# Norm sums of a three-mixer network: an accumulator bank for the first norms, and six of eight tiles added on VectorE

**Profiler page.** How to read it: one execution, slowest core, us unless ns; L and a number is a source line. 1 busy time by engine, 2 the same in 40 slices (tenths; PEclk the granted TensorE clock), 3 DMA queues, 4 the chain that set the end, 5 groups by cost and what they waited for, 6 DMA issues and landing times.

```text
span 3099.9 us, 40034 instructions
## 1 busy us (share of the span) xinstructions
PE 2673.2 (86%) x16578; PEld 1760.5 (57%) x16578; DVE 1430.1 (46%) x2218; ACT 958.7 (31%) x1535; POOL 74.4 (2%) x60
## 2 busy tenths in 40 slices
PE   6969979999989896899997996757784988899997
PEld 5758768888778553444444444544443456444443
DVE  4773525541254455265313553454444333387732
ACT  3322222222222443222222332114543234243321
POOL 0620000000000000000000000000000000000000
PEclk9975788999979755899997995758896999899998
DMA  3100001222212100022221210000001223022221
GB/s 136 69 1 28 29 28 71 94 110 82 82 64 82 55 1 1 28 82 109 109 82 55 109 70 27 1 15 1 30 1 55 82 82 109 28 82 109 92 93 46
DMA packets 27732, 188.10 MB, mean 61 GB/s; under 512 B 3072, under 2 KB 3584, under 8 KB 6048
## 3 DMA queue, kind: packets, MB, share of 16 engines
q1 hardware_dynamic: 27072, 183.77, 16.2%
q10 hardware_dynamic: 480, 1.79, 0.2%
HBM read 183.45 MB, written 2.10 MB: 60 GB/s over the span
## 4 chain that ended last, share of the span: by engine, by line
PE 77%; DVE 13%; ACT 5%; issue 2%; DMA 1%; DVEq 0%; ACTq 0%; POOL 0%; SPq 0%; POOLq 0%
PE ps L428 36%; PE ps L425 20%; PE ps L534 4%; PE ps L1002 1%; PE ps L1348 1%; DVE wsp L409 1%; PE ps L549 1%; ACT wsp L398 1%; DVE wk L618 1%; PE ps L990 1%; DVE wk L2436 1%; PE ps L1370 1%; PE ps L839 1%; DMA raw_w<-slabs 1%; DVE h L621 1%
## 5 line engine op out<-in xcount | busy, mean ns | idle before, releaser
L428 PE MATMUL ps<-hn,wsp 128*128 128x512 f16 x3120 | 693.8, 386 | 28.9 <-DVEq L226 10.3
L409 DVE SCALAR_TENSOR_TENSOR wsp<-raw_w,wsp 128x2048 f16<-128x2048 f32 (+1 forms) x176 | 389.4, 2213 | 473.2 <-ACT wsp L398 462.5
L428 PEld LDWEIGHTS ps<-hn,wsp 128*128 128x128 f16 x3120 | 309.1, 99 | 410.5 <-issue 35.0
L428 PE MATMUL ps<-big,wsp 128*128 128x512 f16 (+2 forms) x2304 | 469.1, 365 | 5.0 <-DVE wk L2064 2.8
L425 PE MATMUL ps<-hn,wsp 128*128 128x264 f16 x3552 | 414.6, 280 | 13.3 <-DVE hn L378 7.8
L425 PEld LDWEIGHTS ps<-hn,wsp 128*128 128x128 f16 x3552 | 352.4, 99 | 74.3 <-issue 14.4
L398 ACT ACTIVATE wsp<-raw_w 128x2048 f16<-128x2048 f32 (+1 forms) x176 | 325.0, 1846 | 168.1 <-PE ps L425 66.4
L428 PEld LDWEIGHTS ps<-big,wsp 128*128 128x128 f16 (+1 forms) x2304 | 231.7, 101 | 232.6 <-issue 6.4
L534 PE MATMUL ps<-cst,wk 128*128 128x2 f32 (+1 forms) x1064 | 155.4, 279 | 101.4 <-DVEq L226 46.7
L425 PE MATMUL ps<-big,wsp 128*128 128x264 f16 x1920 | 220.8, 278 | 0.1
L534 PEld LDWEIGHTS ps<-cst,wk 128*128 128x128 f32 (+1 forms) x1064 | 155.1, 241 | 112.0 <-DVEq L226 47.5
(11 more groups left out here) (349 smaller groups left out, 2704.2 us busy)
## 6 DMA issues: line engine op xcount, KB each, us to landing
raw_w<-slabs SPq DMA_DIRECT2D x166, 1024.0 KB, 5.2
raw_w<-slabs SPq DMA_DIRECT2D x8, 384.0 KB, 5.2
h<-xin SPq DMA_DIRECT2D x1, 2112.0 KB, 8.1
out<-hn SPq DMA_DIRECT2D x8, 256.0 KB, 2.8
big<-memx ACTq DMA_DIRECT2D x1, 1024.0 KB, 4.9
cst<-consts SPq DMA_DIRECT2D x1, 995.5 KB, 9.6
sml<-small SPq DMA_DIRECT2D x1, 768.0 KB, 11.7
wk<-ropes ACTq DMA_DIRECT2D x1, 528.0 KB, 3.6
```

The source lines that it names most:

```text
L409: L.fin(L.eng.scalar_tensor_tensor(wsp[:, n % NW, 1, lo:hi], raw_w[:, q % 2, 0:hi - lo], WSCALE, wsp[:, n % NW, 0, lo:hi], ALU.mult, ALU.s ...
L428: return L.eng.matmul(ps[:rows, b, 0:T], lhsT, rhs, start=start, stop=stop)
```

**Starting point.**

| quantity | value |
|---|---|
| median time of 3 runs | 3124.55 us (3105.73 to 3124.89) |
| profiled execution, its own time | 3101.67 us |
| its span in the trace | 3099.9 us |
| TensorE matmuls (PE) busy | 2673.2 us, 86% of the span |
| TensorE weight loads (PEld) busy | 1760.5 us, 57% |
| VectorE (DVE) busy | 1430.1 us, 46% |
| ScalarE (ACT) busy | 958.7 us, 31% |
| chain that ended last: PE / DVE / ACT | 77% / 13% / 5% |
| the sums of the norms (L534, PE), busy | 155.4 us in 1064 passes |
| mean granted TensorE clock, share of full speed | 0.856 |

**Reference program.**

```python
def rmsnorm(t, g, eps=RMS_EPS):
    tf = t.astype(jnp.float32)
    tf = tf * lax.rsqrt(jnp.mean(tf * tf, axis=-1, keepdims=True) + eps)
    return (tf * g.astype(jnp.float32)).astype(t.dtype)

# first two blocks (mixer: RWKV with pooling, then differential attention)
    hn = rmsnorm(h, g[0])
    m = mixer(hn, ...)
    h = h + rmsnorm(m, g[1])                        # second norm: of a product
    f = sq_relu_mlp(rmsnorm(h, g[2]), w1, w2)       # first norm: of the sum
    h = h + rmsnorm(f, g[3])                        # second norm

# third block
    u = rmsnorm_2(x, norm_mix_w) @ w_in
    x = x + concat(ssd(u), mla(u)) @ w_out
    x = x + memory_attention(rmsnorm_2(x, norm_memx_w), rmsnorm_2(mem, norm_mem_w), ...)
    x = x + conv_ffn(rmsnorm_2(x, norm_ffn_w), ...)
    return rmsnorm_2(x, norm_final_w)
```

**Modification.** The sums of the four first norms that follow a residual addition (`var1` to `var4`) go into a rotating accumulator instead of bank 6. For the seven norms of a product's output (or of the sum behind it, in the third block), VectorE adds the squares of tiles 0 to 5 in the buffer `rs`, and TensorE sums three tiles: `rs` and the squares of tiles 6 and 7. ScalarE's next squares wait for the spread of the norm before, where they waited for its sums.

```diff
-        def sums_pe(L, cnt, done, nt, T, upto):
+        def sums_pe(L, cnt, done, nt, T, upto, name=None):

             while done["j"] < upto:
                 j = done["j"]
                 done["j"] += 1
                 if j == 0:
-                    st_open(L, cnt)
+                    if name:
+                        done["bank"] = acc_open(L, cnt, name)
+                    else:
+                        st_open(L, cnt)
+                        done["bank"] = 6
                 L.take("sq")
...
+        def tail_pe(L, cnt, done, T, upto):
+
+            while done["j"] < upto:
+                j = done["j"]
+                done["j"] += 1
+                if j == 0:
+                    st_open(L, cnt)
+                L.take("sq" if j else "sqa")
+                src = sq[:, j - 1, :] if j else rs
+                at = blocks(T)
+                for i, (s, n) in enumerate(at):
+                    mm = L.eng.matmul(ps[0:n, 6, 2 * i:2 * i + 2], src[:, s:s + n], ones[:, 0:2],
+                                      start=j == 0 and i == 0, stop=j == 2 and i == len(at) - 1)
+                if j == 2:
                     L.put(mm, "st_full")
-                    rms_done.append(L.made["st_full"])
+
+        def square_tile(L, j, src, T, scale=1.0):
+
+            dst = sq[:, j % 2, 0:T] if j else rs[:, 0:T]
+            if j >= 3:
+                L.take("sqd_free")
+            if len(src.shape) == 3:
+                dst = halves(dst, T)
+            L.fin(L.eng.activation(dst, src, ACT.Square, scale=scale), "sqd" if j < 6 else "sq")
+
+        def sum_dve(L, j, T):
+
+            if 1 <= j < 6:
+                L.take("sqd", 2 if j == 1 else 1)
+                ins = L.eng.tensor_tensor(rs[:, 0:T], rs[:, 0:T], sq[:, j % 2, 0:T], ALU.add)
+                L.fin(ins, "sqd_free")
+                if j == 5:
+                    L.tell("sqa")
...
             L.put(mm, "st_full")
+            rms_done.append(L.made["st_full"])
...
             gemm_deep(L, cnt, 32, 16, 2, lambda k: big[:, k * T:(k + 1) * T], T, src="hid",
-                      after=lambda m: sums_pe(L, cnt, done, DT, T, m))
-            sums_pe(L, cnt, done, DT, T, DT)
+                      after=lambda m: tail_pe(L, cnt, done, T, m // 6))
+            tail_pe(L, cnt, done, T, 3)
             spread_pe(L, cnt, T)
...
             gemm_deep(L, cnt, FT2, FT2, 1, lambda k: zt(k), SEQ, src="hid2",
-                      after=lambda m: sums_pe(L, cnt, done4, DT, SEQ, m))
-            sums_pe(L, cnt, done4, DT, SEQ, DT)
+                      after=lambda m: tail_pe(L, cnt, done4, SEQ, m // 6))
+            tail_pe(L, cnt, done4, SEQ, 3)
...
-            for n in range(7):
-                split_lo(L, dcnt)
+            for m in range(8):
+                if m % 2 == 0:
+                    split_lo(L, dcnt)
+                sum_dve(L, m, T)
+                if m % 2 and m < 7:
+                    split_lo(L, dcnt)
...
                 L.take("mt")
                 L.fin(L.eng.tensor_tensor(h2(m), h2(m), sc[:, m % 2, 0:SEQ], ALU.add), "hx")
                 L.tell("mtfree")
+                sum_dve(L, m - 1, SEQ)
```

More of the change, by code:

```diff
@@ L522, in rms_act @@
             root_act(L, T)
-        def sums_pe(L, cnt, done, nt, T, upto):
+        def sums_pe(L, cnt, done, nt, T, upto, name=None):
[8 more added lines that the diff above has]
+                        done["bank"] = 6
+                L.take("sq")
+                at = blocks(T)
+                for i, (s, n) in enumerate(at):
+                    mm = L.eng.matmul(ps[0:n, done["bank"], 2 * i:2 * i + 2], sq[:, j % 2, s:s + n], ones[:, 0:2],
+                                      start=j == 0 and i == 0, stop=j == nt - 1 and i == len(at) - 1)
+                if j < nt - 2:
+                    L.put(mm, "sq_free")
+                if j == nt - 1:
+                    L.put(mm, "acc_full" if name else "st_full")
+        def tail_pe(L, cnt, done, T, upto):
             while done["j"] < upto:
@@ L530, in sums_pe @@
                     st_open(L, cnt)
-                L.take("sq")
+                L.take("sq" if j else "sqa")
+                src = sq[:, j - 1, :] if j else rs
                 at = blocks(T)
                 for i, (s, n) in enumerate(at):
[L534 to L538, removed]
-                    L.put(mm, "st_full")
-                    rms_done.append(L.made["st_full"])
+                    mm = L.eng.matmul(ps[0:n, 6, 2 * i:2 * i + 2], src[:, s:s + n], ones[:, 0:2],
+                                      start=j == 0 and i == 0, stop=j == 2 and i == len(at) - 1)
+                if j == 2:
+                    L.put(mm, "st_full")
+        def square_tile(L, j, src, T, scale=1.0):
[12 more added lines that the diff above has]
+                    L.tell("sqa")
         def spread_pe(L, cnt, T):
@@ L551, in spread_pe, with rms_pe @@
             L.put(mm, "st_full")
-        def rms_pe(L, cnt, nt, T):
-            sums_pe(L, cnt, {"j": 0}, nt, T, nt)
+            rms_done.append(L.made["st_full"])
+        def rms_pe(L, cnt, nt, T, name=None):
+            sums_pe(L, cnt, {"j": 0}, nt, T, nt, name)
             spread_pe(L, cnt, T)
@@ L573, in rms_wide, with rms_dve @@
             L.step(L.eng.reciprocal(rs[:, 0:T], rs[:, 0:T]))
-        def rms_dve(L, width, T, eps, keep=False):
+        def rms_dve(L, width, T, eps, keep=False, name=None):
             r = roots(T)
             n, k = r.shape[0], r.shape[1]
-            L.take("st_full")
-            L.fin(L.eng.tensor_scalar(r, ps[0:n, 6, 0:2 * k:2], 1.0 / width, eps, ALU.mult, ALU.add), "st_free")
+            if name:
+                b, free = acc_named(L, name)
+            else:
+                L.take("st_full")
+                b, free = 6, "st_free"
+            L.fin(L.eng.tensor_scalar(r, ps[0:n, b, 0:2 * k:2], 1.0 / width, eps, ALU.mult, ALU.add), free)
             L.tell("var")
@@ L755, in build, with mlp_pe @@
         block = ctx.enter_context(nc.Block())
-        def mlp_pe(L, cnt, src, T):
-            rms_pe(L, cnt, DT, T)
+        def mlp_pe(L, cnt, src, T, name):
+            rms_pe(L, cnt, DT, T, name)
             gemm_grid(L, cnt, 8, 32, src, T, src="hn")
@@ L769, in second_pe @@
             pe = L.eng
-            rms_pe(L, cnt, DT, SEQ)
+            rms_pe(L, cnt, DT, SEQ, "var4")
             gemm_grid(L, cnt, 8, 30, n2, SEQ, src="hn")
@@ L933, in second_pe @@
             gemm_deep(L, cnt, 16, 16, 2, lambda k: zt(k), SEQ,
-                      after=lambda m: sums_pe(L, cnt, done, DT, SEQ, m))
+                      after=lambda m: tail_pe(L, cnt, done, SEQ, m // 6))
             L.take("memn", 8)
@@ L938, in key_after @@
                 if m == 0:
-                    sums_pe(L, cnt, done, DT, SEQ, DT)
+                    tail_pe(L, cnt, done, SEQ, 3)
                 if m == 2:
@@ L973, in second_pe @@
             gemm_grid(L, cnt, 8, 8, n2, SEQ, src="memo",
-                      after=lambda m: sums_pe(L, cnt, done3, DT, SEQ, m if m > 2 else 0))
-            sums_pe(L, cnt, done3, DT, SEQ, DT)
+                      after=lambda m: tail_pe(L, cnt, done3, SEQ, m // 6))
+            tail_pe(L, cnt, done3, SEQ, 3)
             spread_pe(L, cnt, SEQ)
@@ L1313, in _ @@
                       order=[4, 5, 6, 7, 0, 1, 2, 3],
-                      after=lambda m: sums_pe(L, cnt, done, DT, T0, m if m > 2 else 0))
-            sums_pe(L, cnt, done, DT, T0, DT)
+                      after=lambda m: tail_pe(L, cnt, done, T0, m // 6))
+            tail_pe(L, cnt, done, T0, 3)
             spread_pe(L, cnt, T0)
-            mlp_pe(L, cnt, n1, T0)
-            rms_pe(L, cnt, DT, T0)
+            mlp_pe(L, cnt, n1, T0, "var1")
+            rms_pe(L, cnt, DT, T0, "var2")
             def rope_after(m):
@@ L1401, in _ @@
             gemm_grid(L, cnt, 8, 8, n2, SEQ, src="hn2",
-                      after=lambda m: sums_pe(L, cnt, done2, DT, SEQ, m if m > 2 else 0))
-            sums_pe(L, cnt, done2, DT, SEQ, DT)
+                      after=lambda m: tail_pe(L, cnt, done2, SEQ, m // 6))
+            tail_pe(L, cnt, done2, SEQ, 3)
             spread_pe(L, cnt, SEQ)
-            mlp_pe(L, cnt, n2, SEQ)
+            mlp_pe(L, cnt, n2, SEQ, "var3")
             second_pe(L, cnt)
@@ L1430, in square_out @@
             b = acc_in(L, cnt)
-            square_act(L, m, bank(b, T), T, 1.0 / WSCALE)
+            square_tile(L, m, bank(b, T), T, 1.0 / WSCALE)
             L.fin(unscaled(L, halves(dst(m), T), bank(b, T)), cnt["free"])
@@ L1642, in mt_act @@
                     L.take("hx")
-                    square_act(L, m - 1, h2(m - 1), SEQ)
+                    square_tile(L, m - 1, h2(m - 1), SEQ)
                 if m % per == per - 1 and m < 7:
@@ L1911, in solve, with mlp_dve @@
                 L.step(eng.tensor_tensor(T[0:rows, i + 1:n, 0:i], T[0:rows, i + 1:n, 0:i], t, ALU.add))
-        def mlp_dve(L, hx, nx, T, g):
-            rms_dve(L, D, T, 1e-6, keep=True)
+        def mlp_dve(L, hx, nx, T, g, name):
```

(19 more changed lines are left out.)

**Estimate beforehand.** Where the change touches, TensorE was taken to be on the chain of waits, working or waiting for a neighbour working for the norm. Terms 36 + 20 + 24 = 80 us gave 3045 us, range 3017 to 3076.

**Effect.** Change in run time: -3.0%.

The kernel with the change takes 3030.32 us (median of 4 runs, 3019.05 to 3031.72) against 3124.48 us before: 94.2 us less, a ratio of 0.9701 with a 95% interval of 0.9673 to 0.9729. The profiled execution took 3019.05 us.

A forecast was written before the change was run, and what follows sets the result against it.

The forecast's parts named there:

- First norms: Four norms behind a residual addition: with their own bank, sums start at about 457 instead of 466, ending some 9 us earlier; 36 us.
- The side remark that the clock might stay up there: Sums of the four first norms: if TensorE's clock stays up, the gain is up to 12 us each.
- Second norms: Five of eight sums go, about 1 us per tile; in five norms products run on without other waits: 25 us, 20 counted.
- The 5 us that the forecast took off: Third mixer's output projection, taken as weight-bound: 5 of the 25 us for second norms dropped.
- The two norms where TensorE waited at each tile: Memory output and last down-projection: nine to eleven 2.58 us boundaries vanish, a wait of some 3 us each comes in; 24 us net.
- The strongest counter-case: VectorE additions delay the weight splits, TensorE waits for both, nothing removed counts: 3150 us; chance 0.02 for slower by over 1%.

**Why the prediction was right.**

The forecast was 80 us less, and 94.2 us were measured (3124.48 to 3030.32 us). In the traces the seven stretches of the program that the change touches, each around one or two norms, became 85.6 us shorter. The main cause is that TensorE, which sets the time there, no longer waits so long for the engines that prepare or free what the norms need: four waits (11.79, 11.80, 11.54 and 11.54 us) became 2.86, 2.53, 2.94 and 3.27 us, and of nine gaps of 2.5 to 2.9 us between product tiles, in which TensorE waited and summed, two of 3.5 us are left, beside 320 passes that TensorE need not make.

- *First norms (four, each right behind the residual addition of a second norm), forecast 36 us.* The forecast said that the sums could start after the first of eight residual additions and would end some 9 us earlier, because a tile's sum is slower than an addition. The trace shows 9.0, 9.9, 8.8 and 8.3 us, 35.9 us in all. With the bank put in alone, and the second norms summed as before, the wait behind the first mixer was 2.86 us instead of 11.79, and the stretches with a first norm were 35.7 us shorter. With everything but the bank, the wait was 11.79 us again. The cause is the bank shared with the addition.
- *The side remark that the clock might stay up there* (up to 12 us for each norm in place of 9) did not come true. The granted clock of the sums, by windows of TensorE, before and then after (window, its length, busy time, count, clock):

```profile
466.00:480.30 14.30, 14.24 (x96) 0.50 0.00 1
```

```profile
459.60:461.70 2.10, 2.04 (x26) 1.00 0.00 0
462.40:464.10 1.70, 1.57 (x12) 1.00 0.00 0
466.90:481.15 14.25, 14.21 (x96) 0.50 0.00 1
```

  The last sums of the norm before and their spread ran at the full 2.4 GHz; after 2.86 us of waiting the next sums ran at 1.2 GHz, as they did after 11.79 us, and stayed there for all 96 passes. The Trainium skill, page "TensorE: Matmul & The Clock Gate", Part 1, "What's actually happening", says that the slow state is the default and that activity releases it; the trace agrees on the two levels (0.50 and 1.00), and the 14.21 us of these sums did not release it.
- *Second norms (of a product's output, or in the third block of the sum behind it) whose products run on without waits, forecast 20 us of a possible 25.* Five tiles' sums of about 1 us went from each, and the trace shows 26.0 us in five norms. TensorE had not been idle ahead of these sums; its time in them fell by 4.6 to 5.0 us a norm, 23.7 us of the 26.0. With the second norms' sums changed and the bank left as before, the kernel took 3054.84 us, and the seven stretches were 50.5 us shorter. The 5 us that the forecast took off, because the third mixer's output projection waits for weights, were not lost: that stretch became 5.2 us shorter (246.36 to 241.16 us).
- *The two norms where TensorE waited at each tile, forecast 24 us.* The trace shows 10.1 and 13.6 us, 23.7 in all. The reading was that the wait for eviction and square was the cost, not the passes, and that was right: with the kernel before changed only so that each sum comes one product later, all eight tiles still on TensorE, the two stretches became 23.9 us shorter, and the whole kernel took 3100.12 instead of 3123.82 us. That the number came out so close is in part luck. The forecast's own terms, nine to eleven boundaries of 2.58 us less two new waits of some 3 us, come to 17 to 22 us and not to 24. In the chain, nine gaps and the first sums of the memory output, 26.4 us together, became two gaps of 3.5 us: 19.4 us less. The other 4.4 us came from the products themselves, which the forecast had not counted: three tiles of the memory output that had taken 6.67 to 6.90 us no longer followed a gap, while its eighth now does (6.90 us instead of 5.21), and the last tile of the down-projection went from 15.59 to 14.28 us.
- *The strongest counter-case, that 25 us of additions on VectorE delay the weight splits (3150 us).* It did not occur. With 24 us of further VectorE operations in the same places, five of the seven stretches stayed within 0.2 us; the other two, where TensorE waits for the last addition, became 0.7 and 5.1 us longer, and the kernel took 3040.14 instead of 3030.32 us.
- *The remaining 8.6 us* (94.2 less 85.6) are not in the stretches that the change touches, as far as the two profiles show, and why the medians hold them is open. The untouched part of the program took between 1490 and 1512 us in six profiles, and 13 runs of the kernel before spread from 3098.15 to 3128.78 us. In the profile after, attention ran at a mean clock of 0.81 instead of 0.73, and the mixer of layer 1 needed 15.5 us more. The Trainium skill, page "TensorE: Matmul & The Clock Gate", Part 1, calls the number of slow matmuls at a kernel's start variable from run to run; the spread here lies far behind the start, and no run shows whether it is the same thing or what sets it.

**What to carry to other kernels.**

Where one engine sets the time, look at what it waits for between two long pieces. Here a small sum waited for a square that ScalarE took up only after it had evicted the piece just finished; issued one piece later, the sum waited no more, which gave 23.9 us without moving any work. A bank that one consumer read to the end made the next producer wait for all of it; a second bank turned about 11.7 us of waiting into about 3 in each of four places. Estimates made stretch by stretch held to within 6 us in all three terms, one of them partly by luck, while the median moved by a further 8.6 us that these stretches do not explain.

**What was not expected of the hardware.**

A small addition to a wait cost more than itself here. At the last gap of the down-projection after the change a wait of 2.49 us left the clock at full speed (the 66 products behind it took 14.28 us). With each VectorE addition preceded by a second operation the wait there was 3.22 us, and it was followed by half clock for the sum and by products that took 16.60 us: 0.73 us more waiting, 3.1 us more work, in one profile each. The length of the wait alone does not decide it. In the kernel before, a wait of 1.54 us in the memory output was followed by a tile of 24 products at a mean clock of 0.75 (6.90 us), and a wait of 1.59 us in the down-projection by a tile at 1.00 (14.28 us); windows of TensorE (window, its length, busy time, count, clock):

```profile
2683.00:2689.90 6.90, 6.88 (x24) 0.75 0.08 33
2979.00:2993.00 14.00, 13.84 (x65) 1.00 0.30 103
```

At the gap in the memory output after the change, 2.48 us of waiting was followed by a sum at full speed (1.05 us) and by a tile in 6.90 us, where tiles that run on took 5.2. The sums of the first norms ran at half clock for 14.2 us although TensorE was busy for all of that time.
